# Encoder block with dilated attention: start, first eight steps, hand-over and end re-ordered, last weights asked for in steps 17 to 21

**Profile.** One profiled execution on the slowest core, in us unless ns is written; L12 is line 12 of the kernel. 1 busy time (PEld: TensorE's weight loads), 2 busy tenths in 40 slices (PEclk: granted clock), 3 DMA queues, 4 the chain that ended last, 5 costly groups with the idle time before them and its releaser, 6 DMA issues.

```text
span 1612.8 us, 24717 instructions; the slowest of 8 cores (1582.2 to 1612.8 us)
## 1 busy us (share of the span) xinstructions
PE 1405.8 (87%) x8328; PEld 717.1 (44%) x8328; DVE 796.5 (49%) x1173; ACT 636.6 (39%) x854; POOL 320.8 (20%) x262
## 2 busy tenths in 40 slices
PE   2379999989997999899999994489999999999991
PEld 0134444444544454466666652134444444444440
DVE  1243445445444555454555555455656666664532
ACT  2115555664454433233333331023444444544441
POOL 1000111111011133010000002252323324242310
PEclk9689999999999999999999996799999999999996
DMA  9804765765587856998666454545756667564422
GB/s 224 199 27 90 179 174 151 188 170 124 108 169 156 166 120 124 156 149 148 115 112 95 90 115 130 126 108 135 196 150 171 161 185 171 153 181 127 116 71 99
DMA packets 211489, 226.91 MB, mean 141 GB/s; under 512 B 84528, under 2 KB 147517, under 8 KB 211238
## 3 DMA queue, kind: packets, MB, share of 16 engines
q1 hardware_dynamic: 159414, 155.07, 36.5%
q0 software_dynamic: 45024, 45.09, 20.5%
q10 hardware_dynamic: 6928, 25.17, 4.7%
HBM read 218.12 MB, written 50.94 MB: 167 GB/s over the span
## 4 chain that ended last, share of the span: by engine, by line
PE 70%; DMA 12%; DVE 8%; issue 4%; ACT 3%; SPq 2%; POOL 0%; DVEq 0%; ACTq 0%; POOLq 0%
PE p_pj L712 14%; PE p_pj L720 10%; PE p_pj L728 10%; PE p_st L835 6%; PE p_od L824 4%; PE p_st L846 3%; PE p_st L857 3%; PE p_od L835 3%; PE p_pj L835 3%; PE p_st L808 3%; PE p_st L793 3%; DMA s_xb<-x_res 2%; DMA s_xres<-x 2%; DMA s_rowb<-x 2%; DMA d_scr<-s_odb 2%
## 5 line engine op out<-in xcount | busy, mean ns | idle before, releaser
L955 ACT ACTIVATE s_psb<-p_st 128x1024 bf16<-128x1024 f32 x192 | 186.1, 1021 | 230.3 <-PE p_st L808 228.1
L1160 DVE TENSOR_TENSOR s_pmb<-s_psb,s_masks 128x1024 bf16<-128x1024 bf16 x192 | 133.2, 694 | 115.4 <-ACT s_psb L955 67.0
L728 PE MATMUL p_pj<-s_xnb,s_ws 128*128 128x512 bf16 x512 | 125.1, 388 | 38.2 <-DVE s_kb L1080 37.9
L712 PE MATMUL p_pj<-s_ws,s_xnb 128*128 128x512 bf16 x552 | 134.4, 390 | 20.4 <-DVE s_ws L1025 19.0
L720 PE MATMUL p_pj<-s_xnb,s_ws 128*128 128x512 bf16 (+1 forms) x672 | 132.5, 346 | 10.0 <-ACT s_va L938 5.5
L1080 DVE TENSOR_TENSOR s_kb<-p_pj,s_rb 128x512 bf16<-128x512 f32 (+2 forms) x148 | 83.7, 577 | 112.8 <-PE p_pj L720 112.8
L1344 POOL TENSOR_TENSOR s_merged<-s_mg 128x512 bf16<-128x512 f32 x64 | 87.4, 1366 | 254.0 <-DVE s_mg L1203 254.0
L1322 POOL TENSOR_SCALAR s_ws<-s_stg,s_gain 128x512 bf16<-128x512 f32 x48 | 75.9, 1591 | 268.5 <-DMA s_stg<-w_in 268.5
L1168 DVE COPY s_odb<-p_od 128x1024 f32<-128x1024 f32 x96 | 116.9, 1218 | 21.8 <-DMA d_scr<-s_odb 21.4
L1353 POOL TENSOR_TENSOR s_o<-s_o,s_o 128x512 f32<-128x512 f32 x64 | 103.4, 1616 | 93.5 <-DMA s_o<-o_scr 88.9
L1091 DVE TENSOR_TENSOR s_qb<-p_pj,s_rb 128x512 bf16<-128x512 f32 x64 | 44.2, 690 | 139.4 <-PE p_pj L728 139.4
(11 more groups left out here) (143 smaller groups left out, 2117.0 us busy)
## 6 DMA issues: line engine op xcount, KB each, us to landing
o_scr<-s_odb SPq DMA_DIRECT2D x192, 128.0 KB
s_o<-o_scr SPq DMA_DIRECT2D x96, 256.0 KB, 5.9
s_rowb<-x ACTq DMA_DIRECT2D x45, 512.0 KB, 9.7
s_stg<-w_in SPq DMA_DIRECT2D x18, 1024.0 KB, 15.3
s_xt<-x_nat SPq DMA_DIRECT2D x32, 512.0 KB, 6.5
s_xres<-x SPq DMA_DIRECT2D x32, 512.0 KB, 4.9
out<-s_xres SPq DMA_DIRECT2D x32, 512.0 KB, 3.0
s_xb<-x_res POOLq DMA_DIRECT2D x16, 768.0 KB, 17.1
```

The lines of the kernel that those rows point to most:

```text
L712: ins = PE.matmul(out, lhsT=x[:, dc, 128 * t:128 * t + 128], rhs=w[:, 2, dc, :] if kind == "v" else wai[:, dc, :], start=(dc == 0), stop=( ...
L728: ins = PE.matmul(out[:, q0:q0 + n], lhsT=w[:, 1, dc, 128 * p:128 * p + 128], rhs=x[:, dc, c0:c0 + n], start=(dc == 0), stop=(dc == 7))
L955: ACT.activation(out=psb[n % 2][:, :, :], in_=st[half][:, :, :], func=AF.Exp, scale=0.125).then_inc(sem("exp"), 1)
L1160: DVE.tensor_tensor(out=pmb[n % 2][:, :, :].rearrange("p j (a q) -> p j a q", a=2), in0=psb[n % 2][:, :, :].rearrange("p j (a q) -> p j a ...
```

**Old kernel.**

- median of 3 runs: 1622.21 us (1603.44 to 1757.71)
- the profiled execution's own time: 1613.84 us
- its span, slowest core: 1612.8 us (cores 1582.2 to 1612.8 us)
- TensorE busy / VectorE / ScalarE / GpSimd: 87% / 49% / 39% / 20%
- chain that ended last, by engine: PE 70%, DMA 12%, DVE 8%, issue 4%, ACT 3%
- DMA: 226.9 MB, mean 141 GB/s

**Task.**

```python
D_MODEL, BATCH, SEQ, BRANCH_W, HEAD_DIM = 1024, 4, 8192, 512, 64
DILATED_GROUPS = ((128, 1), (512, 4), (2048, 16))      # (window, dilation), 8 heads each
POOL_WINDOWS = (2, 4, 8, 16)

def reference(...):
    h = _rmsnorm(x, norm_gain[l])
    z = h @ w_in[l]                                     # 1024 -> 8192 columns
    a_in, a_gate, q, k, v, b_gp, g_logits = jnp.split(z, splits, axis=-1)
    y_a = (_multiscale_pool(a_in, w_pool[l], pool_scale[l]) * jax.nn.silu(a_gate)) @ w_proj_a[l]
    att = _dilated_attention(q.reshape(shp), k.reshape(shp), v.reshape(shp), rel_bias)
    y_b = (att * jax.nn.silu(b_gp)) @ w_proj_b[l]
    gates = jax.nn.sigmoid(g_logits.reshape(B, S, 2, D) + b_gate[l])
    merged = gates[:, :, 0] * y_a + gates[:, :, 1] * y_b
    x = x + merged @ w_out[l]
    return _rmsnorm(x, final_gain)

# _dilated_attention: for each group, 129 keys at stride `dilation` around the query,
# s = q.k/8 + bias(relative position); out = sum_g sum_k exp(s) v / sum_g sum_k exp(s)
# _multiscale_pool: centred mean over the window, minus the token, times a 128x128 matrix per group
```

**Change tried.**

- Start: six staging buffers for the first group's weights in place of two; the rows for the first squares come first on ScalarE, with four row buffers in place of three; all k projections come before all q projections.
- Steps 0 to 7 (`LEAD`): in a unit the order is values of the unit before (second half), scores (first half), v and k projections, values (first half), scores (second half), and the other projections; projections rotate over four banks, and the scores use one of the two score tiles. From step 8 the order is that of before.
- Hand-over: chunk 0's gate projections run in step 23 (two in a unit), all eight of chunk 1 after it; the denominators of chunk 0 are summed as rows, inverted, and spread over the partitions by a matmul with a selector (`sel`). The other denominators are done in one piece during chunk 0. Chunk 0's attention outputs have buffers for all four head pairs.
- End: the last four residual tiles have buffers of their own, and are loaded during chunk 7.
- The last part's weights are asked for in steps 17 to 21 in place of 13 to 17 (the output weights stay in step 23); group 2's masks are flipped in step 12 in place of 3.

```diff
+LEAD = 8
     if S == NSTEP:
-        return AHEAD[3 * p:3 * p + 2]
+        return AHEAD[2 * p:2 * p + 1]
...
-    if now in (2, 3):
-        out.append(("fl", now - 1, p))
+    if now in (2, 12):
+        out.append(("fl", 1 if now == 2 else 2, p))
...
 def prologue():
-    for p in range(4):
-        out += [("k", 0, p, i) for i in range(2)] + [("q", 0, p)]
+    out += [("k", 0, p, i) for p in range(4) for i in range(2)] + [("q", 0, p) for p in range(4)]
...
+    stg0 = stg + [at(f"stgf{i}", o, [128, 4, 512], F32) for i, o in enumerate((WS1, WS1 + 8192, WS1 + 16384, AI))]
-    rowb = [at(f"rowb{i}", STT + 4096 * i, [128, D], F32) for i in range(3)]
+    rowb = [at(f"rowb{i}", o, [128, D], F32) for i, o in enumerate((STT, STT + 4096, STT + 8192, MASK + 8192))]
...
+    xres_end = [at(f"xend{i}", o, [128, D], F32) for i, o in enumerate((AI, AI + 4096, STG, STG + 4096))]
...
-    LOADW = {(8, 2): "AG", (13, 2): "GA1", (13, 3): "GB0", (14, 2): "BG", (14, 3): "GA0", (15, 1): "GB1",
-             (16, 1): "PAB0", (17, 1): "PAB1", (23, 0): "WO0", (23, 1): "WO1"}
+    LOADW = {(8, 2): "AG", (17, 2): "GA1", (18, 1): "GB0", (18, 3): "BG", (19, 2): "GA0", (20, 1): "GB1",
+             (20, 3): "PAB0", (21, 2): "PAB1", (23, 0): "WO0", (23, 1): "WO1"}
...
+        def weights0(n):
+            col = MATS[n // 2][0]
+            src = win_d.ap()[512 * (n % 2):512 * (n % 2) + 512, col:col + 512].rearrange("(kc p) c -> p kc c", p=128)
+            SP.dma_start(out=stg0[n][:, :, :], in_=src).then_inc(sem(("stg0", n)), 16)
...
+        def rows_in(g):
+            src = ds_d.ap()[g].rearrange("(h n) -> h n", h=8)
+            SP.dma_start(out=dr[g][:, :], in_=src[:, 0:512]).then_inc(sem("dr" if g < 2 else "dr2"), 16)
+        def denominators_in():
+            sp.wait_ge(*K.at["rp", 3])
+            for g in range(3):
+                SP.dma_start(out=dt[g][:, :], in_=ds_d.ap()[g].rearrange("(p b) -> p b", b=256)).then_inc(sem("dt"), 16)
+        def reciprocals_out():
+            sp.wait_ge("rec", 1)
+            SP.dma_start(out=rec_d.ap().rearrange("h (a b) -> (h a) b", b=256), in_=dt[0][:, :]).then_inc(sem("reco"), 16)
...
         def res_in(c, ti):
-            if n >= 3:
+            if n >= 28:
+                sp.wait_ge(*K.at["x", 7, 7])
+            elif n >= 3:
                 sp.wait_ge(("out", n % 3), 16 * (n // 3))
...
+        def reciprocals(p):                                        # TensorE
+            pe.wait_ge("sel", 1)
+            pe.wait_ge("rec0", 1)
+            out = fill(("rp", p))
+            ins = PE.matmul(out, lhsT=sel[0:8, 128 * p:128 * p + 128], rhs=dr[0][0:8, :],
+                            start=True, stop=True)
+            filled(ins, ("rp", p))
...
                 u = 4 * S + p                                      # TensorE's program
-                for half in range(2):
-                    scores(u, half)
-                if u:
-                    for half in range(2):
-                        values(u - 1, half)
-                for key in first_groups(S + 1, p) + second_groups(S + 1, p):
-                    project(key)
+                if S < LEAD:
+                    if u:
+                        values(u - 1, 1)
+                    scores(u, 0)
+                    for key in first_groups(S + 1, p):
+                        project(key)
+                    values(u, 0)
+                    scores(u, 1)
+                    for key in second_groups(S + 1, p):
+                        project(key)
+                else:
+                    scores(u, 0)
+                    scores(u, 1)
+                    if u > 4 * LEAD:
+                        values(u - 1, 0)
+                    if u:
+                        values(u - 1, 1)
+                    for key in first_groups(S + 1, p) + second_groups(S + 1, p):
+                        project(key)
         for half in range(2):
             values(4 * NSTEP - 1, half)
-        for key in AHEAD[12:]:
+        for key in AHEAD[8:]:
             project(key)
+        for p in range(4):
+            reciprocals(p)
...
+        def first_denominators(g):                                 # VectorE
+            r = (1, 4, 16)[g]
+            dve.wait_ge("dr" if g < 2 else "dr2", 32 if g < 2 else 16)
+            dve.wait_ge("drsum", g - 1)
+            total = dr[0][:, :].rearrange("h (b m r) -> h b m r", b=2, r=r)
+            DVE.tensor_tensor(out=total, in0=total, in1=dr[g][:, :].rearrange("h (b r m) -> h b m r", b=2, r=r),
+                              op=ALU.add).then_inc(sem("drsum"), 1)
+            if g == 2:
+                dve.wait_ge("drsum", 2)
+                DVE.reciprocal(out=dr[0][:, :], in_=dr[0][:, :]).then_inc(sem("rec0"), 1)
...
         sums(4 * NSTEP - 1)
-        for key in AHEAD[12:14]:
+        DVE.tensor_copy(out=sel[:, :].rearrange("k (h f) -> k h f", f=64),
+                        in_=identf[0:8, 0:8].unsqueeze(2).to_broadcast([8, 8, 64])).then_inc(sem("sel"), 1)
+        for key in AHEAD[8:13]:
             evac(key)
-        attended(0, 2)
-        for key in AHEAD[14:]:
+        first_denominators(2)
+        for key in AHEAD[13:]:
             evac(key)
-        denominators(3)
-        pooled(1, 2)
-        pooled(1, 3)
-        attended(0, 3)
+        for p in range(4):
+            attended(0, p)
```

More of the change, by code:

```diff
@@ L172, in __init__ @@
         for g in range(3):
-            self.fill(("bias", g))
+            self.fill(("bias", g), 4)
             self.mark(("pvx", g), "pvx", free=("bias", g))
-        self.projections(prologue())
+        self.projections(prologue(), 4)
         for S in range(NSTEP):
@@ L178, in __init__ @@
                 u = 4 * S + p
-                for half in range(2):
-                    self.scores(u, half)
-                if u:
-                    for half in range(2):
-                        self.values(u - 1, half)
-                self.projections(first_groups(S + 1, p) + second_groups(S + 1, p))
+                if S < LEAD:
+                    if u:
+                        self.values(u - 1, 1)
+                    self.scores(u, 0)
+                    self.projections(first_groups(S + 1, p), 4)
+                    self.values(u, 0)
+                    self.scores(u, 1)
+                    self.projections(second_groups(S + 1, p), 4)
+                else:
+                    if u == 4 * LEAD:
+                        self.before_lead = [self.freed[b] for b in (2, 3)]
+                    self.scores(u, 0)
+                    self.scores(u, 1)
+                    if u > 4 * LEAD:
+                        self.values(u - 1, 0)
+                    if u:
+                        self.values(u - 1, 1)
+                    self.projections(first_groups(S + 1, p) + second_groups(S + 1, p), 2)
         for half in range(2):
             self.values(4 * NSTEP - 1, half)
-        self.projections(AHEAD[12:])
         for b in (2, 3, 4, 5):
-            self.freed[b] = ("exp", 4 * NSTEP - 1, b // 4)
+            self.freed[b] = ("exp", 4 * NSTEP - 1, 1 - (b - 2) // 2)
+        self.projections(AHEAD[8:], 6)
         for b in (6, 7):
             self.freed[b] = ("od", 4 * NSTEP - 1)
+        for p in range(4):
+            self.fill(("rp", p), 8)
+            self.mark(("rsg", 0, p), "rsg", free=("rp", p))
         for c in range(9):
@@ L222, in mark, with projections @@
             self.freed[self.bank[free]] = key
-    def projections(self, keys, nbank=2):
+    def projections(self, keys, nbank):
         for key in keys:
@@ L395, in build_program, with st_of, res_tile, sums_of @@
     od = es.enter_context(nc.psum_tensor("p_od", [128, 2, T], F32))
-    banks = [t[:, :] for t in pj] + [st[0][:, 0, :], st[0][:, 1, :], st[1][:, 0, :], st[1][:, 1, :], od[:, 0, :], od[:, 1, :]]
+    banks = [t[:, :] for t in pj] + [st[1][:, 0, :], st[1][:, 1, :], st[0][:, 0, :], st[0][:, 1, :], od[:, 0, :], od[:, 1, :]]
+    def st_of(u, half):
+        return st[half if u >= 4 * LEAD else 0]
+    def res_tile(n):
+        if n < 28:
+            return xres[n % 3], ("xres", n % 3), 16 * (n // 3 + 1)
+        return xres_end[n - 28], ("xend", n - 28), 16
+    def sums_of(c, p):
+        if c == 0:
+            return ([ob[g][p] for g in range(3)] if p < 2 else obx[p - 2]), ("oin0", p), 48
+        return [ob[g][p % 2] for g in range(3)], ("oin", p % 2), 48 * ((4 * c + p) // 2 - 1)
     def bank(key):
@@ L588, in sp_program @@
             mask_out(g)
-        for n in range(2, 6):
-            weights(0, n)
         mask_in(0)
@@ L610, in sp_program @@
                     weights(*CONV[S, p])
-                if S in (1, 2) and p == 2:
-                    mask_in(S)
+                if S in (1, 11) and p == 2:
+                    if S == 11:
+                        sp.wait_ge("sq", len(SQUARES))
+                    mask_in(1 if S == 1 else 2)
                 if S == 23 and p == 0:
                     sp.wait_ge(*K.at[("e",) + last_use[23]])
[L615 to L619, removed]
```

(113 more changed lines are left out.)

181 lines of the change are left out of this document (99 added, 82 removed).

**After the run.** Run time went down by 4.7%.

The changed kernel takes 1531.76 us (median of 4 runs, 1529.77 to 1548.1) against 1614.01 us for the kernel before on the same chip: a ratio of 0.9533, 95% interval 0.9423 to 0.9644. The profiled execution took 1548.1 us, with a span of 1546.1 us on its slowest core, core 0 (1501.2 to 1546.1 us). A run in which the cores of a die are slowed is left out of every ratio, so 0.9533 is not the quotient of the two medians; without the row trip only one run in four is left, and its profile is compared on cores 4 to 7 alone. The profiled execution of the changed kernel is the longest of its four.

What follows compares the result with a forecast made beforehand. The prediction took TensorE to bound the kernel wherever it is fed, and the change to act where it is not. Four gains, together 101 us, less some 8 given back, led from 1622 to about 1525 us, range 1490 to 1572.

Steps and rivals of the forecast that it cites:

- Start: From 30 to 100 us: six staging buffers let all six weight loads run back to back; first step some 22 us earlier.
- First eight steps: Steps 0 to 7: interleaved scores, values and projections, with projections over four banks, take back 13 us of TensorE's idle time.
- Hand-over: From 960 to 1080 us: spreading reciprocals by TensorE and gate projections in the gap take back 32 us idle, 6 slow clock.
- End: Last 53 us: four residual tiles loaded beforehand leave 16.7 us of matmuls and some 8 for the last tile; 28 less.
- Later weights: Last part's weights now load in steps that read the widest input tiles; some 8 us given back.

**Why the prediction was right, and which of its terms were not.**

The main cause of the measured 0.9533 is in four places in which TensorE was starved, each of 10 to 20 us. Between equal events of the two traces the start is 19.3 us shorter, steps 0 to 7 are 10.3, the hand-over from attention to the last part is 17.5 and the end 20.0; steps 12 to 15 add 4.5. The traced stretches lose 80.0 us in all, of which steps 8 to 11 hold 5.0 that vary as much from run to run. Experiments that undo one thing show the gain of the end and most of that of steps 0 to 7; that of the hand-over is read from the two traces, and that of the start is shown for its parts together only. The prediction of 1525 us added four gains to 101 and gave back 8; taken from its 1622, that is 1529 and not 1525.

**Start: forecast 22, measured 19.3; the wait was read rightly, but the gain does not hang on the buffers alone.** The prediction read a 24.7 us weight load in the chain of waits, which could be asked for only when an earlier staging buffer had been converted, and put the whole gain on six buffers. For the kernel before that reading holds. In the chain of its core 0 three loads follow each other through one buffer:

```profile
3.63 25.89 DMA s_stg<-w_in
...
31.37 21.43 DMA s_stg<-w_in
...
54.64 21.33 DMA s_stg<-w_in
```

In the changed kernel all six loads are asked for by 29.2 us and have landed by 49.5 on every core, and the chain (core 0) goes through the bias rows and the masks instead:

```profile
8.26 24.16 DMA s_onehot<-onehot
...
45.26 29.66 DMA s_masks<-pd_scr
```

But with two buffers put back in the changed kernel, the first score came at 88.6 us, against 82.9 to 85.6 with six and 102.2 before: there the buffers are worth 3 to 6 us. The change re-orders more at the start: the transfers, and, which its list does not say, VectorE's order, where a diagonal of 0.29 us that waits for a matmul now stands behind the conversions of two weight loads. With two buffers and the diagonal in front again, the first score came at 104.0 us. In that kernel (core 3) the two loads had landed at 34.7 and 40.1 us, and their conversions start at 50.0, behind the diagonal's wait of 16.06 us. The Trainium skill says that VectorE, ScalarE and GpSimd take instructions strictly in order ("Perfetto Trace Analysis", section "Tensor Engine Instruction"); the trace agrees, with these 16.06 us. The failed step is to put the whole 22 us on the buffers and nothing on the re-ordering, which brings the first score to 88.6 us without them. How the 19.3 us divide stays open, since six buffers in VectorE's old order were not tried.

**First eight steps: forecast 13, measured 10.3.** The prediction took a part of TensorE's idle time there. With the old order of all steps put back alone, steps 2 to 7 took 234.2 us in place of 226.3, so the interleaving with four banks is worth 7.9 us there. TensorE's waits for evacuations (the copies out of its result banks) were exchanged in part for a new one: between 100 and 445 us it now waits 16.9 us for masked scores, since values follow their scores in the same unit.

```profile
PE p_od L929 <- DVE s_pmb L1304: 16.9, 9, 5.4
```

**Hand-over: forecast 38, measured 17.5; this term was off by half.** The prediction took back 32 us of idle time and 6 of slow clock, since ScalarE and VectorE waited in line behind the denominators' trips through memory. The waits of the kernel before bear that reading out: TensorE waited for VectorE's gates and for the attention outputs times the reciprocals (core 7, 970 to 1130 us):

```profile
PE p_pj L793 <- DVE s_sgb L1123: 16.0, 1, 16.0
PE p_st L846 <- DVE s_BT L1149: 12.3, 1, 12.3
```

TensorE's idle time from VectorE's copy of the sums of unit 92 (of 96 units of attention) to the first output matmul fell from 47.2 to 26.4 us (130.7 less 83.5 us busy, 113.2 less 86.8). So 20.8 of the 32 us came back; the 6 us of clock did not, as the busy time rose by 3.3. The prediction took all but some 13 us of the gap for filled. Three waits stand there now (TensorE, core 0, 905 to 1080 us):

```profile
PE p_pj L887 <- DVE s_hT L1343: 10.1, 1, 10.1
PE p_st L938 <- DVE s_dr L1324: 9.1, 1, 9.1
PE p_od L929 <- DVE s_odb L1312: 9.0, 2, 8.5
```

The first is for the scaled input of chunk 2, and it stays when the trip told of next is left out (8.0 to 10.9 us on cores 4 to 7, against 8.5 to 9.7). The second one is still a trip of the denominators through memory, that of group 2's rows. With these rows left out, the stretch from the copy of the last unit to the first gate took 11.4 to 12.8 us in place of 23.3 to 24.6 (cores 4 to 7), so this trip alone is about 12 of the missing 20. It also stands ahead of work that the prediction had at nothing: the spread by a selector is eight f32 matmuls, and behind the wait they run at a granted clock of 0.50 (1.2 GHz).

```profile
977.33 7.16 PE L938 MATMUL p_st<-s_dr,s_sel 8*128 8x512 f32 x8 [9.11 <-DVE s_dr L1324]
```

The third wait comes from VectorE's order. VectorE sits 6.01 us on an input tile of chunk 1, and the mask of the last scores and the copy of the sums stand behind it, while TensorE waits 8.54 us for that copy:

```profile
946.05 1.41 DVE L1343 SCALAR_TENSOR_TENSOR s_hT<-s_xt,s_gain,s_r 128x512 bf16<-128x512 f32 x2 [6.01 <-DMA s_xt<-x_nat]
...
949.78 0.69 DVE L1304 TENSOR_TENSOR s_pmb<-s_psb,s_masks 128x1024 bf16<-128x1024 bf16 x1
950.38 1.22 DVE L1312 COPY s_odb<-p_od 128x1024 f32<-128x1024 f32 x1
```

What the first and the third wait would give back was not tried.

**End: forecast 28, measured 20.0.** The cause is right: with the four residual fetches put back alone, one after another, the last matmul to the end took 31.6 us in place of 12.6. The prediction left 8 us behind the matmuls for the last tile's arithmetic and store. That tile does take 7.5 us (its residual add starts at 1538.58 us on core 0, and the end is at 1546.1). But a tile takes up to 5.0 us through VectorE and ScalarE in turn (the add of the tile before starts at 1533.62), more than the some 3.6 us of its 16 matmuls, and so the tiles queue up behind each other and 12.6 us remain. The rest of the 8 us too much is the start of the sum: it held 36.3 us without matmuls in the last 53 us of the slowest core, and the stretch behind the last matmul was 32.6 us in the median.

**Later weights: forecast a loss of 8, measured a gain of 4.5.** The sign was wrong. The prediction feared that the weight loads, moved to steps 17 to 21, would crowd the wide input tiles there. With the loads back in steps 13 to 17, steps 12 to 15 took 125.9 us in place of 121.4, and steps 16 to 19 the same 135.6. Between 545 and 685 us the loads then share the queue with six wide input tiles, which landed after 25.9 us in place of 10.0 on the core compared. With the loads in steps 17 to 21, in five profiles, 29 of 40 cores took the 135.6 us in steps 16 to 19, and the others 136.1 to 142.6. Why most cores bear it there was not shown. The Trainium skill says that transfers asked for by different engines run on the same 16 DMA engines and interleave ("DMA: Bandwidth & Descriptors", section "Issuing engines are not separate DMA queues"); the trace agrees, in that spills on another queue were late as well beside these loads: on the core compared VectorE waited 16.3 us for them between 545 and 685 us, and without the loads such a wait is not among its four longest ones, down to 4.8 us. The row with the loads:

```profile
DVE s_odb L1312 <- DMA d_scr<-s_odb: 16.3, 4, 5.3
```

So the errors (about 3, 3, 20 and 8 us too much; too little by 12 for the weights, 5 for steps 8 to 11 and 3 for the rest) cancelled in good part: 93 us forecast, 80.0 between the traces. That the time came within 7 us of 1525 is in part luck, and it fell inside the range.

**What to carry to other kernels.**

When the chain of waits ends in a long transfer, ask when it was issued and what released its buffer. Two remedies for one wait need not add up: in the re-ordered start of this kernel the deeper buffers were worth 3 to 6 us, and with two buffers one 0.29 us operation that stood too early in VectorE's order was worth 15.4. Undo each alone, in both orders, before a gain is put down to one. A gap that is filled with other work is closed only when every trip through memory in it is off the path; count the trips that remain, and the new matmuls at the clock of that stretch. Compare two schedules between equal events, not between equal times.

**What was not expected of the hardware.**

A load of 768 KB in the middle of the attention part landed 10.0 us after its issue, and 25.9 us with the last part's weight loads on the same queue beside it (medians of six, core 7). With the trip of the denominators taken out, the granted clock of the stretch from the last copy to the first gate rose from 0.74 to 0.98 on cores 4 to 7. The eight f32 matmuls in it took 7.16 us on each of these cores, at a granted clock of 0.50, behind a wait of 8.1 to 11.3 us; with a wait of 1.2 us or less ahead of them they took 4.66, 4.14, 3.67 and 3.67 us, at 0.77, 0.87, 1.00 and 1.00. So a wait of 8 to 11 us cost about 12.
